# Scaling of attention probabilities moved from GpSimd to VectorE, with turns and one eviction placed anew

**Profile.** How to read it: one execution, slowest core, us unless ns; L and a number is a source line. 1 busy time by engine, 2 the same in 40 slices (tenths; PEclk the granted TensorE clock), 3 DMA queues, 4 the chain that set the end, 5 groups by cost and what they waited for, 6 DMA issues and landing times.

```text
span 1775.0 us, 25451 instructions
## 1 busy us (share of the span) xinstructions
PE 1764.3 (99%) x9437; PEld 1476.8 (83%) x9437; DVE 1222.4 (69%) x1750; ACT 990.3 (56%) x1348; POOL 241.6 (14%) x263
## 2 busy tenths in 40 slices
PE   9999999999999999999999999999999999999999
PEld 7888877888888888877888877788888877788887
DVE  6775677677557755777676489966775589867763
ACT  6554586565445554666555376555554467655551
POOL 0000131000000000320000277300001395100000
PEclk9999999999999999999999999999999999999999
DMA  8656472665546564644565554545656554555651
GB/s 273 221 194 204 139 212 73 189 189 189 211 145 190 192 223 141 196 132 143 179 196 200 186 191 142 180 133 185 197 189 212 164 177 154 180 165 175 190 201 74
DMA packets 221517, 316.26 MB, mean 178 GB/s; under 512 B 14168, under 2 KB 162288, under 8 KB 221168
## 3 DMA queue, kind: packets, MB, share of 16 engines
q1 hardware_dynamic: 221392, 315.02, 54.5%
q10 hardware_dynamic: 32, 0.01, 0.0%
HBM read 313.94 MB, written 1.05 MB: 177 GB/s over the span
## 4 chain that ended last, share of the span: by engine, by line
PE 92%; DVE 4%; ACT 2%; DVEq 1%; issue 1%; ACTq 0%; POOL 0%; POOLq 0%
PE ps L2167 25%; PE ps L2031 16%; PE ps L2033 15%; PE ps L2032 15%; PE ps L2168 13%; DVE w_lo L1265 2%; PE ps L2041 1%; PE ps L2285 1%; PE ps L2258 1%; PE ps L2273 1%; PE ps L2213 1%; DVE score L1807 1%; ACT w_hi L731 1%; PE ps L2569 1%; DVEq L1810 1%
## 5 line engine op out<-in xcount | busy, mean ns | idle before, releaser
L1265 DVE TENSOR_TENSOR w_lo<-raw,w_hi 128x2048 fp32r<-128x2048 f32 (+2 forms) x291 | 661.4, 2295 | 194.2 <-ACT w_hi L731 193.0
L2167 PE MATMUL ps<-aT,w_hi 128*128 128x512 f32 x1920 | 667.9, 392 | 0.0
L731 ACT ACTIVATE w_hi<-raw 128x2048 fp32r<-128x2048 f32 (+2 forms) x293 | 545.5, 1891 | 156.1 <-PE ps L2033 153.3
L2168 PE MATMUL ps<-aT,w_lo 128*128 128x256 f32 x1920 | 537.7, 280 | 0.0
L2167 PEld LDWEIGHTS ps<-aT,w_hi 128*128 128x128 f32 x1920 | 359.2, 187 | 79.5
L2168 PEld LDWEIGHTS ps<-aT,w_lo 128*128 128x128 f32 x1920 | 362.9, 189 | 0.2
L2031 PE MATMUL ps<-w_hi,aT 128*128 128x512 f32 (+2 forms) x768 | 307.9, 401 | 3.2 <-DVE w_lo L1477 1.1
L2033 PE MATMUL ps<-w_hi,aT 128*128 128x512 f32 (+2 forms) x768 | 294.9, 384 | 0.0
L2032 PE MATMUL ps<-w_lo,aT 128*128 128x512 f32 (+2 forms) x768 | 294.2, 383 | 0.0
L2031 PE MATMUL ps<-w_hi,gT_hi 128*128 128x512 f32 x528 | 206.0, 390 | 0.0
L2033 PE MATMUL ps<-w_hi,gT_lo 128*128 128x512 f32 x528 | 205.6, 389 | 0.0
(11 more groups left out here) (302 smaller groups left out, 1725.2 us busy)
## 6 DMA issues: line engine op xcount, KB each, us to landing
raw<-in_w_in SPq DMA_DIRECT2D x120, 512.0 KB, 4.5
raw<-in_w_ffn_down SPq DMA_DIRECT2D x88, 512.0 KB, 4.5
raw<-in_w_ffn_in SPq DMA_DIRECT2D x88, 512.0 KB, 4.9
raw<-in_w_ffn_gate SPq DMA_DIRECT2D x86, 512.0 KB, 4.2
raw<-in_w_ffn_up SPq DMA_DIRECT2D x86, 512.0 KB, 5.2
raw<-in_w_ffn_out SPq DMA_DIRECT2D x44, 512.0 KB, 4.7
raw<-in_w_out SPq DMA_DIRECT2D x32, 512.0 KB, 4.9
raw<-in_w_ck SPq DMA_DIRECT2D x8, 512.0 KB, 3.9
```

The costliest lines, as they stand in the source:

```text
L731: nc.scalar.activation(dst, src, ACT.Copy).then_inc(units_hi, 1)
L1265: V.tensor_tensor(o, a, h, ALU.subtract).then_inc(units_split, 1)
L2167: M(o, wh, aT[:, :, k, :], start=k == 0, stop=False, skip_group_check=True)
L2168: r = M(o[:, 0], wl, aT_hi[:, k, :], start=False, stop=k == KC - 1, skip_group_check=True)
```

**Timings so far.**

| what | value |
|---|---|
| time, median of 3 | 1777.09 us |
| profiled execution: its time, its span | 1776.74 us, 1775.0 us |
| TensorE (PE) busy | 1764.3 us, 99% |
| VectorE (DVE) busy | 1222.4 us, 69% |
| ScalarE (ACT) busy | 990.3 us, 56% |
| GpSimd (POOL) busy | 241.6 us, 14% |
| chain that ended last | PE 92%, DVE 4%, ACT 2% |

**Reference program.**

```python
def masked_softmax(s, valid):
    s = jnp.where(valid, s.astype(jnp.float32), NEG)
    m = jnp.max(s, axis=-1, keepdims=True)
    p = jnp.where(valid, jnp.exp(s - m), 0.0)
    return p / jnp.maximum(jnp.sum(p, axis=-1, keepdims=True), 1.0)
...
    # first block's mixer: the compressed keys and values
    def compress(k, pos, w1, w2):
        blocks = k[:, :, cidx, :] + pos
        flat = blocks.reshape(B, G, n_cmp, CMP_LEN * Dh)
        return jax.nn.gelu(flat @ w1) @ w2
...
    return g[..., 0:1] * o_cmp + g[..., 1:2] * o_slc + g[..., 2:3] * o_win
...
    # second block's layer: its projection, cut into tiles of up to 512 columns
    proj = h @ w_in
```

**Modification.** There are four parts. SCALED1 goes from 7 to 1, so in each of the first block's two layers VectorE scales pairs 1 to 6 itself, with four instructions a pair, and GpSimd scales pair 0 alone. In `beside_ck`, the turn of pair 1 moves from after the second product group of unit 2 to ahead of the scores at its start, and that of pair 2 from the start of unit 3 to the end of unit 2. In the second block, ScalarE evicts the first half of tile 5 ahead of a split, and the second half after it. `full_k` learns to wait for halves of a unit, but no call passes that argument.

```diff
--- before.py
+++ after.py
@@ -63,7 +63,7 @@
 GAIN_FFN1, GAIN_MIX, GAIN_FFN2, GAIN_ATTN, GAIN_FFN, GAIN_FINAL = (2 * KC * k for k in range(6))
 
 PAIRS1, PAIRS2 = 12, 8
-SCALED1 = 7
+SCALED1 = 1
 TJ1, TJ2 = 11, 10
 STAGES1, STAGES2 = 12, 14
 
@@ -248,6 +248,7 @@
         quarter_hi = sem("quarter_hi")
         quarter_split = sem("quarter_split")
         half_hi = sem("half_hi")
+        half_split = sem("half_split")
         gains_ready = sem("gains_ready")
         x_ready = sem("x_ready")
         final_scaled = sem("final_scaled")
@@ -1194,9 +1195,10 @@
                 win_split(6, 1)
                 probs_turned(0)
                 exps(1)
+                evac_half(5, 0)
                 split(st, P2_WIN + 14)
                 diff_out(0)
-                evac(5)
+                evac_half(5, 1)
                 head_squares(4)
                 item(6)
                 probs_turned(1)
@@ -1268,7 +1270,8 @@
 
                 s = st.slot(p)
                 dve.wait_ge(half_hi, n + 1)
-                V.tensor_tensor(w_lo[:, s, 0:1024], raw[:, s, 0:1024], w_hi[:, s, 0:1024].bitcast(F32), ALU.subtract)
+                V.tensor_tensor(w_lo[:, s, 0:1024], raw[:, s, 0:1024], w_hi[:, s, 0:1024].bitcast(F32), ALU.subtract)\
+                    .then_inc(half_split, 1)
                 dve.wait_ge(units_hi, st.index(p) + 1)
                 V.tensor_tensor(w_lo[:, s, 1024:2048], raw[:, s, 1024:2048], w_hi[:, s, 1024:2048].bitcast(F32),
                                 ALU.subtract).then_inc(units_split, 1)
@@ -2052,12 +2055,12 @@
 
                 return lambda j, k: stage(src, ready, n, 1, banks) if (j, k) == (0, 2) else None
 
-            def full_k(st, S, pt, it, banks, m, beside=None, before=None, half=None):
+            def full_k(st, S, pt, it, banks, m, beside=None, before=None, half=None, halves=None):
 
 
                 for j, i in ((0, 0), (0, 1), (1, 0), (1, 1)) if S is None else ((0, 0), (1, 0), (0, 1), (1, 1)):
                     p = pt + j
-                    if i == 0:
+                    if i == 0 and halves is None:
                         split_ready(st, p, it)
                     if before is not None and j == 0:
                         before(i)
@@ -2066,6 +2069,10 @@
                         pe.wait_ge(stage_ready, S + (1 + 2 * i + j))
                     for c in range(4):
                         k = 4 * j + c
+                        if i == 0 and c == 0 and halves is not None:
+                            pe.wait_ge(halves, j + 1)
+                        if i == 0 and c == 2 and halves is not None:
+                            split_ready(st, p, it)
                         o = three(ps[:, banks[i], 0:m], aT_hi[:, k, P * i:P * i + P], aT_lo[:, k, P * i:P * i + P],
                                   w_hi[:, st.slot(p), 512 * c:512 * c + m], w_lo[:, st.slot(p), 512 * c:512 * c + m],
                                   k == 0, k == KC - 1)
@@ -2330,16 +2337,14 @@
 
                 def beside_ck(u, c):
                     if c == 0:
-                        if u == 3:
-                            pair_turn(2)
+                        if u == 2:
+                            pair_turn(1)
                         pair_qk(u + 1)
                         if u == 2:
                             projected(4)
                         if u >= 2:
                             pair_pv(u - 2)
-                    if c == 1 and u == 2:
-                        pair_turn(1)
-                    if c == 3 and u in (0, 3):
+                    if c == 3 and u != 1:
                         pair_turn(u)
 
                 pe.wait_ge(flat_lo_done, l + 1)
```

**Predicted.** TensorE's own idle time was taken to bound the gain at 3.2 us. Minus 1.1 us for the eviction and plus 2 for the two layers were put at about plus 0.8, so 1777.8 us, range 1775.4 to 1780.4.

**Effect.** Run time stayed within half a per cent, up by 0.22%.

The changed kernel takes 1781.09 us (median of 14 runs, 1780.87 to 1781.5), the kernel before beside it 1777.27 us: 3.82 us more, a ratio of 1.0022 with a 95% interval of 1.0015 to 1.0028. It is slower, by about the 0.2% at which "no change" was to end.

The account below looks back on a forecast made before the run.

Parts of the forecast that it names:

- That TensorE sets the pace and its waits bound the gain: Whole span: TensorE is busy nearly throughout; the three waits reached total 3.2 us, under 0.2% of 1777 us.
- That the moved eviction removes its 1.1 us almost whole: First product into a bank ScalarE must evict: the bank is free some 2 us sooner, removing nearly all of 1.1 us.
- That a pair costs VectorE about 1.3 us more: Scaling on VectorE: four scalings of 374 ns, 1.5 us, replace one 0.17 us multiply, about 1.3 us more a pair.
- That VectorE has about 0.33 us idle in a pass and then falls behind, by about 1 us a pass over three passes: Compression stage: 0.33 us idle in passes of some 4.5 us, so next masks slip about 1 us a pass, three passes.
- TensorE's loss there at about 1 us a layer: Compression stage: TensorE loses about 1 us a layer after the 0.63 us wait and its likes are gone.
- TensorE's room of 0 to 2.4 us: Compression stage: the room TensorE had before the next masks in the kernel before, 0 to 2.4 us.
- The sum: Whole kernel: minus 1.1 us for the eviction, plus 2 us for the two layers, about plus 0.8 us.
- The way to the other side: Turns one step ahead let products cover VectorE's lag; all three waits go, nothing comes back, 1774.0 us; no separate chance.

**Why the prediction was wrong.**

The main cause: pairs 1 to 4 are scaled in the compression stage, where VectorE was already busy 4.15 to 4.21 us of passes of 4.40 to 4.76 us. The four scalings lengthen a pass to 5.19 us, with 5.11 of VectorE (the first to 5.81, with 5.72), and TensorE, which needs VectorE's results in every pass, is held back: its way through the stage, from a layer's first scores to the fold products behind it, grew from 58.54 to 64.22 us, two layers together. With the scaling alone changed the kernel took 1783.0 us against 1777.15; with the scaling left on GpSimd and everything else changed it took 1774.47 us. With only pairs 5 and 6 on VectorE, behind those passes, it took 1774.56 us.

- *That TensorE sets the pace and its waits bound the gain* held in sum, though not for the eviction by itself. The three waits that the change reaches (for GpSimd's scaling, for the eviction, for the mask) were put at 3.2 us; turns and eviction without the scaling gave 2.68 us.
- *That the moved eviction removes its 1.1 us almost whole* was right in kind and low in size. It gave 1.67 us, 0.85 and 0.82 in the two layers. TensorE's weight loads had waited 2.0 us for the same two evictions, longer than the products' own 1.1, and the gain lies between.
- *That a pair costs VectorE about 1.3 us more* was near: VectorE's busy time grew by 13.7 us over 12 pairs, 1.14 us each. The 1.5 us for four scalings was the mean of one times four, and it counts overlap twice; by their busy time, 2.5 us for eight, four take 1.25 us.
- *That VectorE has about 0.33 us idle in a pass and then falls behind, by about 1 us a pass over three passes* was the right mechanism and near the right size: the passes of the stage grew by 3.10 us together in the first layer and 3.06 in the second.
- *TensorE's loss there at about 1 us a layer* is the step that failed. It let TensorE's room of 0 to 2.4 us before the scores that wait for a mask, with the waits for GpSimd that go away, take up about two thirds of that lag. The loss measured 2.99 us in the first layer and 2.69 in the second, so they took up almost nothing. The room was read at the mask alone. But a turn also waits for the scaling of its own pair and for VectorE's copy of the pair before, and the value product waits for the copy of its own pair; both copies stand behind the scalings. In the changed kernel the waits put down to these copies came to 6.5 us over both layers, that for the mask to 0.3. With the copies ahead of the scalings the kernel took 1778.94 us: the value product no longer waited, the turns still waited 4.1 us for the scalings themselves, and the stage's loss was 3.54 us, 1.77 a layer. So of 2.84 us a layer on average, about 1.07 lay in copies behind the scalings; 1.77 stayed when they were moved ahead, still 0.77 more than the 1 us forecast.
- The sum had +0.8 us (its terms, minus 1.1 and plus 2, make +0.9, and 1777.8 is 0.7 above 1777.09; the slip is small). With the measured terms it is 5.68 - 1.67 = +4.0. The measured 1781.09 us, 3.82 more than the kernel before, lies past the top of the range, 1780.4, and just inside the outcome "slower by over 0.2%", which was given 0.09.
- *The way to the other side*, in which turns one step ahead cover VectorE's lag and all three waits go, at 1774.0 us, was reached almost to the number, 1774.47 us, but only while GpSimd scales, and the nearness is in part luck: the turns still waited 0.8 us, and the eviction gave 1.64 us in place of 1.1. There the stage became 0.99 us shorter (57.55 us). On VectorE the moved turns changed nothing, 64.24 us without and 64.22 with them; they only moved the wait from the mask to the turn.

**What to carry to other kernels.**

Before work is moved to an engine, read its busy time in the very stretch and pass where the work will run, not its mean over the span: VectorE's mean was 69%, but in the passes of the compression stage it was 88 to 94%. Price a lengthened pass as the new pass length minus the old, for every pass: here 3.10 us in the first layer, of which TensorE lost 2.99. Then list everything that a consumer takes from that engine in a pass, since the one that comes last sets the wait: here a turn's scaling and copy, and not the mask. A small gain can also hide beside a larger loss in one change: the turns and the eviction, kept without the scaling, are worth 2.68 us.

**What the runs showed of the hardware.**

Some instructions of GpSimd and VectorE took longer where they ran side by side. Freed from scaling, GpSimd starts its rotation early, together with a split on VectorE: its first multiply takes 2.54 us, until just behind that split (241.00 to 243.29), and the next of the same shape 0.46 us. The four scalings of pair 1, beside that rotation, take 1.77 us; those of pairs 2 to 4, with GpSimd idle, 1.25 us. GpSimd's and VectorE's rows of the kernel after:

```profile
241.06 2.54 POOL L613 TENSOR_TENSOR row_rot<-proj,rot 128x128 f32<-128x128 f32 x1
243.56 0.46 POOL L614 TENSOR_TENSOR row_rot<-proj,rot 128x128 f32<-128x128 f32 x1
```

```profile
243.55 1.77 DVE L1585 TENSOR_SCALAR att<-att,factor,gates 128x128 f32<-128x128 f32 x4
```

In the second layer it is 2.56 us for the multiply and 1.71 us for the scalings. So about 0.5 us of the growth of pair 1's pass, which the prediction did not count, goes with the rotation. The kernel with pairs 5 and 6 alone on VectorE shows the same at another place: there the rotation comes beside the scalings of pair 5, which take 1.48 and 1.51 us in the two layers, against 1.25 in the changed kernel, where the rotation is over by then. No run took the rotation away from pair 1, so that the two engines hold each other up there is argued from these rows. The Trainium skill's page "SBUF — State Buffer", section "Who interferes with whom", states that a VectorE instruction with two inputs in SBUF contends with a GpSimd instruction that reads SBUF; the 2.54 us beside the split agree with that.

Even so, leaving the scaling on GpSimd was worth it here. Its multiplies ran between two splits, beside the masks (243.08 to 244.70 in the kernel before, with the next split at 244.96). The Trainium skill's page "Perfetto Trace Analysis", section "Optimizing Scalar/DVE Operations", says that work taken off a saturated VectorE to GpSimd may make sense, but might not help because the two share a port. In this case it helps: 1774.47 us with the scaling on GpSimd against 1781.09 us.
